# Attention sinks as the bias of four logarithms per item, in the second part of attention

## What was changed

In the second part of attention TensorE no longer adds the sinks. The first matmul of the sums starts the accumulation instead, and the logarithm is taken in four pieces, one for each of the four heads that lie side by side, each with the exponential of its sink as a bias per partition (f32). The first part is as before. The eight columns of biases come from eight more columns of the small parameter input, by one more exponential of 128x8 early in the kernel.

```diff
+        esink8 = sb("esink8", [128, 8], F32)
...
                     e.activation(out=esink[:, 0, :], in_=sink_t, func=AF.Exp).then_inc(esink_done, 1)
+                    e.activation(out=esink8[:, :], in_=sink_t8, func=AF.Exp).then_inc(esink_done, 1)
...
+                    if n_n == 2 * EARLY_TILES + 1:
+                        e.wait_ge(esink_done, 2)
                     ds = dsb[:, n_n % 2, 0:4 * nq]
-                    e.activation(out=ds, in_=pb[b][:, 0:4 * nq], func=AF.Ln).then_inc(emptied[b], 1)
+                    if n_n <= 2 * EARLY_TILES:
+                        e.activation(out=ds, in_=pb[b][:, 0:4 * nq], func=AF.Ln).then_inc(emptied[b], 1)
+                    else:
+
+                        for r in range(4):
+                            j = kb * 4 + r
+                            ins = e.activation(out=ds[:, r * nq:(r + 1) * nq], in_=pb[b][:, r * nq:(r + 1) * nq], func=AF.Ln, bias=esink8[:, j:j + 1])
+                        ins.then_inc(emptied[b], 1)
                     e.wait_ge(emptied[b], u)
                     e.activation(out=ds, in_=ds, func=AF.Exp, scale=-1.0).then_inc(rd_done, 1)
...
                     if a == items[0]:
                         e.wait_ge(parts, 7)
-
-                    for hf in range(2):
+                    folded = items.index(a) < 2 * EARLY_TILES
+
+                    for hf in range(2) if folded else ():
                         e.matmul(pb[bd][hf * 64:(hf + 1) * 64, 0:W].rearrange("p (r q) -> p r q", r=4), lhsT=ones_bf[:, :],
                                  rhs=esr[:, kb, hf, :].unsqueeze(2).to_broadcast([128, 4, nq]), start=True, stop=False)
...
                         for hf in range(2):
-                            ins = e.matmul(pb[bd][hf * 64:(hf + 1) * 64, 0:W], lhsT=ones_bf[0:nk, :], rhs=pt[0:nk, n % 4, hf, 0:W], start=False, stop=last)
+                            ins = e.matmul(pb[bd][hf * 64:(hf + 1) * 64, 0:W], lhsT=ones_bf[0:nk, :], rhs=pt[0:nk, n % 4, hf, 0:W], start=first and not folded, stop=last)
```

More of the change, by code:

```diff
@@ L292, in build_program @@
     ng = din("ng", [1, D])
-    par = din("par", [128, 37])
+    par = din("par", [128, 45])
     cINV = din("cINV", [128, 128])
@@ L323, in build_program @@
         ones_bf = sb("ones_bf", [128, 64], BF16)
-        pars = sb("pars", [128, 37], F32)
+        pars = sb("pars", [128, 45], F32)
         invc = sb("invc", [128, 8, 16], F32)
         esr = sb("esr", [128, 2, 2, 4], BF16)
+        esink8 = sb("esink8", [128, 8], F32)
         xrx = sb("xrx", [128, 2, CH], F32)
@@ L330, in build_program @@
         ident, bd_bf = cm[:, 0:128], cm[:, 128:256]
-        qgcol, kgcol, psc8, sink_t, emask = pars[:, 0:1], pars[:, 1:2], pars[:, 10:18], pars[:, 18:34], pars[:, 34:37]
+        qgcol, kgcol, psc8, sink_t, emask, sink_t8 = pars[:, 0:1], pars[:, 1:2], pars[:, 10:18], pars[:, 18:34], pars[:, 34:37], pars[:, 37:45]
         mT = qm
@@ L1204 @@
         inv[:, blk, :] = w * (np.float32(1.0) / np.minimum(w, np.arange(16) + 1).astype(np.float32))
-    par = np.zeros((128, 37), np.float32)
+    par = np.zeros((128, 45), np.float32)
     par[:, 0] = np.tile(f(q_norm_gain)[0], 2)
@@ L1209 @@
     par[0:3, 34:37] = np.eye(3)
+    par[:, 37:45] = np.repeat(f(attn_sinks)[0].reshape(2, 2, 4).transpose(1, 0, 2).reshape(2, 8), 64, axis=0)
     par[:, 10:18] = f(pool_scale)[0].reshape(8, 128).T
```

## The program it belongs to

```python
def sink_attention(q, k, v, bias, sinks, mask):
    ...
    s = sinks.astype(jnp.float32).reshape(N_KV_HEADS, GROUP_REP, 1, 1)
    m = jnp.maximum(jnp.max(logits, axis=-1, keepdims=True), s)
    p = jnp.exp(logits - m)
    denom = jnp.sum(p, axis=-1, keepdims=True) + jnp.exp(s - m)
    out = jnp.einsum('...grqk,...kgd->...qgrd', (p / denom).astype(v.dtype), v)
    return out.reshape(*out.shape[:-3], ATTN_WIDTH)
```

## Where the time went without the edit

| | |
|---|---|
| time, median of 3 | 732.9 us |
| profiled execution, time | 731.2 us |
| its span on the slowest core | 729.7 us |
| TensorE busy in the span | 658.8 us, 90% |
| ScalarE busy | 337.2 us, 46% |
| VectorE busy | 295.5 us, 40% |
| sink matmuls (L1067), all 72 | 14.4 us busy |
| logarithms of the sums (L746), all 36 | first at 335.9 us, last at 534.1 us |
| granted TensorE clock, 420 to 560 us | 1.00 |

### Profiler output for the unedited kernel

How to read it: one execution, slowest core, us unless ns; L and a number is a source line. 1 busy time by engine, 2 the same in 40 slices (tenths; PEclk the granted TensorE clock), 3 DMA queues, 4 the chain that set the end, 5 groups by cost and what they waited for, 6 DMA issues and landing times.

```text
span 729.7 us, 12247 instructions; the slowest of 8 cores (721.7 to 729.7 us)
## 1 busy us (share of the span) xinstructions
PE 658.8 (90%) x3868; PEld 347.9 (48%) x3868; DVE 295.5 (40%) x466; ACT 337.2 (46%) x596; POOL 171.5 (24%) x233
## 2 busy tenths in 40 slices
PE   3777877999999999995677999999999999999998
PEld 2444443555555555551232444444455555555554
DVE  1465553330002445454688454555552222112243
ACT  4276664883333323346776777776721111111100
POOL 3100001000006867340000122222223223223210
PEclk9999999999999999998998999999999999999999
DMA  8968758112220123130002444353367876653463
GB/s 190 243 174 116 96 150 126 30 30 36 38 44 11 22 42 44 29 49 11 1 15 37 90 73 60 58 74 59 59 132 187 184 167 143 131 106 59 71 177 149
DMA packets 36270, 64.08 MB, mean 88 GB/s; under 512 B 3665, under 2 KB 18193, under 8 KB 36210
## 3 DMA queue, kind: packets, MB, share of 16 engines
q0 software_dynamic: 17552, 31.27, 28.2%
q1 hardware_dynamic: 18656, 32.05, 16.2%
q10 hardware_dynamic: 2, 0.00, 0.0%
HBM read 82.39 MB, written 12.64 MB: 130 GB/s over the span
## 4 chain that ended last, share of the span: by engine, by line
PE 67%; ACT 11%; issue 8%; DMA 4%; POOL 4%; DVE 4%; ACTq 0%; DVEq 0%; POOLq 0%
PE psum L972 57%; DMA ring<-wts 4%; ACT ga L706 2%; PE psum L1051 2%; PE psum L1077 2%; PE psum L1081 2%; ACT arena L736 2%; ACT ga L681 2%; PE psum L1028 2%; ACT ga L708 1%; PE psum L1067 1%; POOL arena L641 1%; POOL arena L645 1%; POOL arena L649 1%; ACT arena L767 1%
## 5 line engine op out<-in xcount | busy, mean ns | idle before, releaser
L972 PE MATMUL psum<-hT,ring 128*128 128x416 bf16 x2000 | 377.9, 343 | 11.0 <-DVE hT L817 5.5
L972 PEld LDWEIGHTS psum<-hT,ring 128*128 128x128 bf16 x2000 | 193.5, 99 | 173.4 <-issue 29.1
L592 POOL DMA_DIRECT2D ring<-wts x116 | 63.4, 549 | 304.9 <-PE psum L972 291.1
L795 ACT ACTIVATE arena<-psum 128x416 bf16<-128x416 f32 x48 | 24.7, 517 | 122.1 <-PE psum L972 122.0
L736 ACT ACTIVATE arena<-psum 128x1024 bf16<-128x1024 f32 (+1 forms) x70 | 65.2, 932 | 17.9 <-PE psum L1051 15.1
L940 DVE SCALAR_TENSOR_TENSOR arena<-arena,psum 128x416 f32<-128x416 bf16 x48 | 28.2, 588 | 109.1 <-PE psum L972 109.1
L870 DVE TENSOR_TENSOR arena<-arena 128x1024 bf16<-128x1024 bf16 (+1 forms) x70 | 45.0, 648 | 51.4 <-ACT arena L736 36.4
L972 PE MATMUL psum<-ga,ring 128*128 128x416 bf16 x320 | 62.9, 339 | 0.8 <-DMA ring<-wts 0.8
L972 PE MATMUL psum<-gp,ring 128*128 128x416 bf16 x320 | 62.9, 339 | 0.0
L972 PE MATMUL psum<-qm,ring 128*128 128x416 bf16 x320 | 58.4, 339 | 0.0
L898 DVE TENSOR_TENSOR arena<-arena 128x860 f32<-128x860 f32 (+1 forms) x20 | 21.4, 1072 | 74.0 <-ACT arena L760 67.4
(11 more groups left out here) (84 smaller groups left out, 632.5 us busy)
## 6 DMA issues: line engine op xcount, KB each, us to landing
ring<-wts POOLq DMA_DIRECT2D x116, 256.0 KB, 4.4
gp<-x SPq DMA_DIRECT2D x16, 512.0 KB, 14.8
yT<-arena SPq DMA_DIRECT2D x28, 208.0 KB, 2.0
arena<-xT SPq DMA_DIRECT2D x6, 832.0 KB, 5.8
scr<-ga SPq DMA_DIRECT2D x1, 3072.0 KB, 34.1
arena<-scr SPq DMA_DIRECT2D x4, 512.0 KB, 7.8
pw_sb<-xT SPq DMA_DIRECT2D x6, 208.0 KB, 4.4
xrx<-xT SPq DMA_DIRECT2D x6, 208.0 KB, 5.0
```

The costliest lines, as they stand in the source:

```text
L592: e.dma_start(out=ring[:, i % RING, :], in_=wts[STORED.index((typ, j))]).then_inc(w_in[i % RING], 16)
L795: e.activation(out=th[:, n_m % 2, w, :], in_=pb[b][:, 0:CH], func=AF.Tanh, scale=0.5).then_inc(emptied[b], 1)
L972: ins = e.matmul(pb[b][:, 0:CH], lhsT=wb[:, kc, :], rhs=src[:, kc, cols(c)], start=(kc == 0), stop=(kc == 7))
```

## On the chip

The kernel needs nearly the same time, 0.31% more.

The change made the kernel slower: 735.55 us median (22 runs) against 733.48 us (22 runs), a ratio of 1.0031 with a 95% interval of 1.0017 to 1.0045. The profiled execution took 735.91 us, with a span of 734.3 us on its slowest core; that of before had been one of the quicker executions, 731.2 us. So the two profiles lie further apart than the two kernels.

The account below looks back on a forecast made before the run. TensorE was taken to set the pace in the second part of attention, with ScalarE work costing only as TensorE waits. 732.9 - 4.4 (removed matmuls) + 1.4 (waits) = 729.9 us, range 727.5 to 734.5.

Parts of the forecast that it names:

- 4.4 us off for the removed matmuls: Second part of attention: removed sink matmul pairs save TensorE 0.24 us in each of 18 items, about 0.1 us in four small.
- 1.4 us back for waits on ScalarE: Second part of attention: 1.4 us added to the sum where longer logarithms queue ahead of an exponential and TensorE waits.
- nothing for any other stage: Outside the second part of attention: the sum 732.9 - 4.4 + 1.4 us holds no term.
- ScalarE's price: Second part of attention: four logarithms of about 280 ns, 1.12 us, for one: 0.53 us more an item, 11.5 us over 22.
- I give back 1 to 2 us: Second part of attention: allowance for TensorE waiting where longer logarithms queue ahead of the exponential its next score tile needs.
- The strongest way to the other side: Second part of attention: ScalarE's queue stays full, all 22 items pass on 0.53 us, 11.7 against 4.4 us, giving 740 us.

## Afterwards

### Why the prediction was wrong

The forecast was 729.9 us, 0.4% faster, within 727.5 to 734.5. Measured were 735.55 us and 0.31% slower. The forecast was a sum: 4.4 us off for the removed matmuls, 1.4 us back for waits on ScalarE, nothing for any other stage. Two of its steps failed: the 1.4 us, and the nothing for the stage ahead of attention.

**The main cause of the slower time is not in attention.** With the change, more cores run part of the opening stage, ahead of any attention, at TensorE's lower clock. In the two profiles of the change the opening took 331.2 and 332.2 us with 13.7 and 15.4 us at half clock; in the two of the kernel before, 329.0 and 328.8 us with 9.0 and 9.8 us. In the first of each pair TensorE was busy for 288.9 against 286.7 us of the opening and idle for 42.3 us in both, so it was its speed and not its waits. Both profiles of the kernel before were of quick executions, so the 2.2 to 3.4 us between them overstate the gap. Over all compared runs it is smaller but clear: 43% and 39% of the cores had a mean clock under 0.979 with the change, 22% without it, and a core spent 28.0 us of its span at half clock with the change (29 runs) and 25.5 us without it (73 runs), worked out from its mean clock. Such a low-clocked core's span is 3.5 to 5 us longer (732.0 against 727.0 us in the first 19 runs of the change), and the time is that of the slowest of eight cores: each of the 29 runs of the change had at least one such core, while 16 of 73 runs of before had none. The mean core span rose by 0.8 us (728.4 to 729.2), about what a share 20 points larger gives at some 4 us a core; that of the slowest core by 1.4 (732.4 to 733.8, or 733.5 without one run of 743.55 us). The prediction had no term for the opening.

What sets it off stays open. With the small exponential early in the opening the share was 33 to 43% in four builds, without it 15 to 30% in five others. But that exponential alone cost 0.05% (interval -0.16 to +0.26%), the wider input alone 0.05%, both with the new tile 0.27% (0.11 to 0.43%). The whole change with the exponential moved out of the opening still cost 0.23% (0.07 to 0.39%) at a share of 27%, and the new attention with nothing added to the opening 0.18% (-0.01 to +0.38%). So the exponential can't be the whole cause. Nor does the share explain every build: with the exponential moved, a core spent only 26.3 us at half clock, yet the mean core span was 0.9 us over that of the kernel before in the same session.

**Attention gave 0.4 us, not 3.0.** Three points:

- The removed matmuls were a little over-sized: 0.24 us a pair was read from its start to the next pair's start, but the first pair of a group takes that in either kernel. The group became 0.21 us shorter, and TensorE's busy time in the second part fell by 3.5 us. With the matmuls alone taken out, that part went from 133.3 to 129.7 us: this mechanism was right.
- ScalarE's price was right in size, 0.54 us an item against 0.53, but by luck: two errors cancelled. The prediction took four pieces of 280 ns, one after the other, from the durations of unbiased logarithms. Cutting the logarithm into four without a bias costs just 0.19 us, as pieces overlap; a bias per partition makes a piece 366 ns, and four 1.14 us in place of 0.79. The Trainium skill, "ScalarE: Activation LUTs", section "What ACT_TABLE_LOAD costs", puts a pointer operand such as this bias at about 93 ns an instruction, and says that instructions back to back overlap by about 93 ns. The traces are near it: the bias added 86 ns to a piece in the mean, and neighbouring pieces overlapped by 0.11 us (four of 280 ns in 0.79 us, four of 366 ns in 1.14 us).
- **The step that failed in attention is "I give back 1 to 2 us".** The waits of TensorE in the second part went from 3.0 to 5.9 us, and that part was 132.9 us with the change against 129.7 us with the matmuls alone out, so ScalarE's side took back 3.2 us. The prediction spread ScalarE's load over the whole stretch (75% to 82%; measured, 73% to 81%), where the waits stand at a few places: behind pairs of gate operations of 1.6 us, where ScalarE has no pause. There the whole 0.54 us was passed on (0.94 to 1.49 us, twice). Four waits grew and one came new, each by about half a microsecond, 2.6 us together. The strongest way to the other side, all 22 items passing it on, did not come: 5 of 22 did.

**Even the saved TensorE time would hardly have shown.** With the matmuls alone out, the second part of attention was 3.6 us shorter, yet the kernel was 0.06% faster (-0.06 to +0.17%), with 1.5 us less in the mean core span (728.7 to 727.2 us). TensorE now waited for weight blocks in the dense stage behind attention: these waits rose from 0.6 to 2.1 us a core, and the dense stage from 186.8 to 188.9 us, where no other profile had over 187.5 in the mean over cores; two cores also had 3.4 and 3.8 us at half clock in it. That the blocks were late because attention ended sooner is the likely reading, not a tested one. The share of low-clocked cores was 30%. The prediction's sum subtracted the attention term from the total one to one, which the stage behind it did not allow.

The stated range ended at 734.5 us. It had no room for anything outside attention, although the one profile of before already showed cores from 721.7 to 729.7 us, a spread larger than the effect.

### What to carry to other kernels

Price work moved to an engine with slack at the places where that engine is already behind, not by its mean load: five of 22 items carried the whole loss in attention. Before counting on a gain in one stage, look at what the next stage waits for; here the dense stage behind attention took back 2.1 of 3.6 us, 1.5 of them as waits for weights. And with eight cores whose spans differ by 8 us, an effect of 2 us can come from how many cores have a long opening, so compare means and clocks by core, and build the kernel before a second time, before giving a cause to 0.2%.

### What the runs showed of the hardware

- A bias per partition on ScalarE: logarithms of 128 columns from PSUM took 366 ns with it and 280 ns without; four in a row 1.14 and 0.79 us. Those of 16 columns took 286 and 209 ns.
- Pairs of matmuls that write the two halves of the partitions, 512 columns each: a pair lasts 0.38 to 0.41 us, but pairs follow each other after 0.21 to 0.22 us, and the second of a group after 0.24 us.
- TensorE's clock in the opening falls to its lower level (1.2 GHz) at 52 to 58, 73 to 78 or 90 to 96, 100 to 106 and 121 to 126 us, in a stretch in which TensorE has pauses (on core 0 before, it was busy for 18.8 of the 25 us from 50 us on, and for 19.8 of the 25 us from 100 us on); a core has one to four of these falls. Around the last two it stays there for 3.4 us on some cores and 6.8 us on others of the same execution. Over the eleven profiles the 21 cores with 20.5 us at half clock reached attention at 333.5 us, the 67 others at 329.7 us; TensorE was busy for 290.9 and 287.1 us until then, and idle for 42.6 and 42.5 us. How many cores have the longer ones shifts with small edits, and for identical openings too; no run here says why.
